# Issuing expert weights in another order: up weights of e+3 ahead of the down weights of e+1

## The diff under test

The refill of one expert is split in two functions. SyncE first issues the up weights of expert 2 (after up of 0); then, for each e, it issues the up weights of e+3 (after up of e+1) and after them the down weights of e+1 (after down of e). The counter of extra blocks on the down side becomes a register of its own. The last rounds are written out behind the loop. No other engine's code is touched.

```diff
+            downs = sp.alloc_register("sp_downs")
+            sp.reg_mov(downs, 0)
+
-            def refill(e, p):
+            def refill_up(e, p):
 
                 later = sp.value_load(flags[0:1, bass.ds(e * LATER, 1)], min_val=0, max_val=1)
                 with sp.If(later):
                     sp.reg_add(blocks, blocks, 1)
                     sp.wait_ge(sem("late_h_mm"), sp.snap(blocks))
                     sp.sem_inc(sem("late_released"), 1)
                 for r in range(KD // 2):
                     sp.wait_ge(sem("h_mm"), KD // 2 * e + (r + 1))
                     load_gu(e + 2, p, (r,))
-                refill_down(e, later)
-
-            def refill_down(e, later):
-
+
+            def refill_down(e):
+
+                later = sp.value_load(flags[0:1, bass.ds(e * LATER, 1)], min_val=0, max_val=1)
                 sp.wait_ge(sem("y_mm"), e + 1)
                 sp.sem_inc(sem("late_released"), 1)
                 with sp.If(later):
-                    sp.wait_ge(sem("late_y_mm"), sp.snap(blocks))
+                    sp.reg_add(downs, downs, 1)
+                    sp.wait_ge(sem("late_y_mm"), sp.snap(downs))
                     sp.sem_inc(sem("late_released"), 1)
                 load_dn(e + 1)
 
-            with expert_loop(sp, 0, E // 2 - 1) as i:
+            refill_up(0, 0)
+            with expert_loop(sp, 0, E // 2 - 2) as i:
                 for p in range(2):
-                    refill(2 * i + p, p)
+                    refill_up(2 * i + p + 1, 1 - p)
+                    refill_down(2 * i + p)
+            refill_up(E - 3, 1)
+            refill_down(E - 4)
+            refill_down(E - 3)
```

## The program it belongs to

```python
logits = (h @ router_w).astype(jnp.float32) + router_b.astype(jnp.float32)
top_logit, top_idx = lax.top_k(logits, TOP_K)          # TOP_K = 4 of 32 experts
gate = jax.nn.softmax(top_logit, axis=-1)
...
def expert_block(args):
    xe, e = args
    gu = xe @ w_gate_up[e] + b_gate_up[e]              # w_gate_up[e]: 1024 x 2048
    gt, up = jnp.split(gu, 2, axis=-1)
    gt = jnp.minimum(gt, SWIGLU_LIMIT)
    up = jnp.clip(up, -SWIGLU_LIMIT, SWIGLU_LIMIT)
    act = (up + 1.0) * (gt * jax.nn.sigmoid(SWIGLU_ALPHA * gt))
    return act @ w_down[e] + b_down[e]                 # w_down[e]: 1024 x 1024
```

## The kernel as it stood

| what | value |
|---|---|
| median of 3 runs | 1428.81 us (1428.18 to 1431.21) |
| the profiled execution's own time | 1429.73 us |
| its span | 1427.7 us |
| TensorE matmuls, busy | 1309.6 us (92%) |
| TensorE waits for down weights (line 1238) | 18.7 us |
| read from memory | 440.47 MB |
| transfer rate in the full slices of the expert loop | 427 to 431 GB/s |
| up weights, issue to landing, median | 28.8 us for each 2 MB part |
| down weights, issue to landing, median | 20.2 us for each 2 MB part |

### One profiled run, no edit

The page is one execution under the profiler, slowest core; times in us unless marked ns, Lnnn a source line. Parts: engine busy times, 40 slices in busy tenths (PEclk is TensorE's granted clock), DMA queues, the critical chain, the costliest instruction groups (busy, mean ns, idle before and its releaser), DMA issues.

```text
span 1427.7 us, 17975 instructions
## 1 busy us (share of the span) xinstructions
PE 1309.6 (92%) x6708; PEld 650.0 (46%) x6709; DVE 398.1 (28%) x964; ACT 187.2 (13%) x327; POOL 87.7 (6%) x68
## 2 busy tenths in 40 slices
PE   6997997996998999999998999999999999999986
PEld 4764665794554434344343434434433343343332
DVE  2498447445253111111111111111112111121111
ACT  2111153212021000110010001001000100001002
POOL 4402001006130000000000000000000000000000
PEclk9999999896998999999999999999999999999989
DMA  9658422014576399999999799999999999999971
GB/s 215 166 132 72 124 74 59 1 60 165 199 331 268 140 431 427 429 429 427 429 430 427 310 397 430 428 427 428 430 427 429 429 427 429 429 427 430 429 297 39
DMA packets 41346, 445.35 MB, mean 312 GB/s; under 512 B 5376, under 2 KB 6544, under 8 KB 16512
## 3 DMA queue, kind: packets, MB, share of 16 engines
q1 hardware_dynamic: 38224, 436.95, 76.1%
q0 software_dynamic: 2368, 5.82, 1.9%
q10 hardware_dynamic: 720, 2.12, 0.7%
HBM read 440.47 MB, written 4.39 MB: 312 GB/s over the span
## 4 chain that ended last, share of the span: by engine, by line
PE 64%; DMA 27%; DVE 4%; issue 2%; ACT 1%; SPq 1%; ACTq 0%; DVEq 0%
DMA arena<-in_w_down 24%; PE ps L1223 18%; PE ps L1238 12%; PE ps L875 9%; PE ps L1195 4%; PE ps L1245 3%; DMA arena<-in_w_main 3%; PE ps L1112 2%; PE ps L981 1%; PE ps L1105 1%; PE ps L1014 1%; PE ps L1005 1%; PE ps L1017 1%; PE ps L1218 1%; DVE arena L1435 1%
## 5 line engine op out<-in xcount | busy, mean ns | idle before, releaser
L1223 PE MATMUL ps<-arena 128*64 128x512 f32 (+1 forms) x2176 | 461.4, 594 | 0.0
L1223 PEld LDWEIGHTS ps<-arena 128*64 128x64 f32 (+1 forms) x2176 | 163.4, 136 | 277.2 <-issue 272.1
L1238 PE MATMUL ps<-arena 128*64 128x512 f32 x1024 | 228.9, 594 | 19.0 <-DMA arena<-in_w_down 18.7
L1754 DVE TENSOR_SCALAR arena<-ps 128x512 f32<-128x512 f32 (+1 forms) x34 | 23.5, 691 | 609.9 <-PE ps L1223 609.9
L875 PE MATMUL ps<-arena 128*128 128x320 f32 x576 | 162.2, 445 | 18.2 <-DMA arena<-in_w_main 12.6
L1238 PEld LDWEIGHTS ps<-arena 128*64 128x64 f32 x1024 | 76.5, 137 | 165.9 <-issue 126.0
L875 PEld LDWEIGHTS ps<-arena 128*128 128x128 f32 x576 | 112.5, 196 | 67.7 <-issue 24.0
L1195 PE MATMUL ps<-arena 128*128 128x128 bf16 (+3 forms) x1152 | 95.9, 221 | 1.7 <-issue 1.7
L1245 PE MATMUL ps<-arena 128*128 128x512 f32 (+1 forms) x204 | 84.6, 633 | 10.2 <-ACT arena L785 7.3
L779 ACT ACTIVATE arena<-arena 128x512 f32<-128x512 f32 x32 | 20.2, 630 | 534.4 <-DVE arena L1754 534.4
L1195 PEld LDWEIGHTS ps<-arena 128*128 128x128 bf16 (+1 forms) x1152 | 71.3, 98 | 37.6 <-issue 17.0
(11 more groups left out here) (303 smaller groups left out, 929.4 us busy)
## 6 DMA issues: line engine op xcount, KB each, us to landing
arena<-in_w_gate_up SPq DMA_DIRECT2D x128, 2048.0 KB, 28.8
arena<-in_w_down SPq DMA_DIRECT2D x64, 2048.0 KB, 20.2
arena<-in_w_main SPq DMA_DIRECT2D x40, 512.0 KB, 3.8
arena<-in_w_merge_out SPq DMA_DIRECT2D x1, 4096.0 KB, 13.0
arena<-in_w_conv_out POOLq DMA_DIRECT2D x1, 2048.0 KB, 9.8
arena<-in_w_delta_out SPq DMA_DIRECT2D x1, 2048.0 KB, 7.9
out_delta_s<-arena POOLq DMA_DIRECT2D x1, 2048.0 KB, 10.7
arena<-in_xT SPq DMA_DIRECT2D x1, 1280.0 KB, 6.3
```

The lines of the kernel that those rows point to most:

```text
L1223: m = pe.matmul(outs[q], tokens[:, k // 4, k % 4], w[:, k, q * 512:(q + 1) * 512], start=False, stop=(k == KD - 1))
L1238: m = pe.matmul(ps[SLOTS * c:SLOTS * (c + 1), 2, :], actT[:, k % 4, a:a + SLOTS], weights[:, k, c * 512:(c + 1) * 512], start=(k == 0), st ...
L1754: ts(tmp[0:n], gate, LIMIT, None, ALU.min).then_inc(clamped, 1)
```

## Forecast, written ahead of the run

The prediction took expert weight transfers to bound the kernel once routing is done. It summed 1428.8 + 2 (start) + 7 (expert 10) = 1437.8 us, between 1430.5 and 1444, with slower at 0.83.

## On the chip

The edit cost 0.81% of the run time.

With the change the kernel takes 1441.15 us (median; 1438.91 to 1442.06) against 1428.55 us before: a ratio of 1.0081, 95% interval 1.0059 to 1.0104. It is 12.6 us slower. The profiled execution took 1441.96 us, its span is 1440.0 us, 12.3 us more than before.

A forecast was written before the change was run, and what follows sets the result against it.

The forecast's parts named there:

- The bound: After routing, expert weight transfers set the pace: about 29.3 us per expert at 429 GB/s, against about 27.5 us for TensorE.
- The start: First experts: down weights land behind another 8.4 MB (19.6 us), but up weights of 3 start earlier; 2 us late.
- Expert 10: At its extra block the queue is empty from about 741 to 759.5 us, 18.3 us against 11.5; adds 7 us.
- The reason given for it: At expert 10: up weights of 11 went earlier; those of 12 await the extra up product, down weights of 10 behind.
- The end: Transfers set the pace up to the wait at 1341.84 us, so some 9 us last; the tail is TensorE's in both.
- The strongest way to the other side: Earlier transfers remove TensorE's 18.7 us of waits for down weights, ending near 1412 us; chance of faster 0.09.

## Afterwards

### Why the prediction was right

The forecast was slower, 1437.8 us; it is 1441.15. The main cause of the measured outcome: the new order puts another 8.4 MB of up weights ahead of each expert's down weights, which TensorE wants first. It costs in two places. At expert 10 TensorE stops for an extra block (32 more slots for an expert with more than 64 rows, with the same weights), and the queue then has nothing left to move: 6.1 us. At the start of the expert loop the earlier transfers pay back most of the 8.4 MB, but not all: 4.9 us. The other 1.3 of the span's 12.3 us lie ahead of the loop (0.7) and at the end (0.6). With the extra blocks left out of both kernels the two orders take 1390.2 and 1390.65 us, each known to about 4 us; with them 1428.55 and 1441.15. So most of the 12.6 us appears only together with the extra blocks.

- **The bound.** The forecast said that the transfers set the pace, 29.3 us for each expert. Between the down products of experts 9 and 29 the kernels without extra blocks took 587.3 us in either order, 29.36 us for each of 20 experts. The full slices moved 426 to 430 GB/s in the changed kernel and 427 to 431 before. That is close to the 435.2 GB/s that the Trainium skill (DMA: Bandwidth & Descriptors, "Where 436 GB/s comes from") gives as the ceiling of the ports into SBUF; the same section holds that reads from HBM are bound near 358 GB/s, and that is not what this core, running alone, shows.
- **The start: right in kind, too small.** The forecast said that the reordering costs 19.6 us of queue and that an earlier start pays back all but 2. It was all but 4.9 us from the up product of expert 1 to the down product of 9. With the early start alone taken away this stretch grew by another 16 us, from 275.2 to 291.2, so the repayment is real. The term that was mis-sized: the 2 us tacitly took the up product of expert 2 to start when it did before. It started 32.7 us after that of expert 1 instead of 28.4: TensorE's instruction stream paused (2.9 us more, see the last section), and the 32 matmuls after the pause took 1.3 us longer. That product frees the next buffer, so the queue ran partly dry at 500 to 520 us (357 and 362 GB/s, about 3 us).
- **Expert 10: right, by the right amount.** The forecast was 18.3 us of empty queue against 11.5, so 7 more. The stretch from the down product of 9 to that of 29 is 17.4 us over the steady 587.3 us after the change and 11.3 before, so 6.1 more, and the queue's gap, from about 747 to 764.7 us, fits that. A second execution of the order before, with SyncE's program alone altered, had 601.2 us where the first had 598.6, of which 1.7 us were TensorE's own pace, so the 6.1 is good to about 2 us. The queue stood at 0 GB/s from 750 to 760 us, where it had moved 431 GB/s from 740 to 760 us before.
- **The reason given for it: right for the larger part.** The forecast named two: the up weights of 11 had already gone, and SyncE holds the down weights of 10 behind its wait for the extra block. The second is the smaller. Where SyncE issued the down weights first at that expert, 1.1 of the 6.1 us came back (603.6 against 604.7 us), an estimated 2.7 if TensorE had run as fast there as in the changed kernel. Where the same hold was put into the order of before, the kernel took 1428.6 us against 1428.83, and the queue ran on at 428 GB/s during the hold. The rest is the order: at the stop, the new order has one buffer of 4.2 MB left to fill, about 10 us, until the extra block frees the next one, and the old order has 12.6 MB, about 29 us. With the down weights issued first the gap at the stop shrank to some 8 us, but the queue ran short again in the next 60 us, by some 9 us in all, because the next refills wait for products that TensorE computes only after the stop (the last of them for the up product of 12).
- **The end: right.** From the second half of the down product of 29 to the end, 86.5 us against 85.9, and in neither kernel does TensorE wait for weights in it. This is also why the loss at the start lasts. Without the extra blocks the same stretch is 58.0 us in the new order and 63.3 before. There the order of before still waits for the weights of expert 30 and the new order, which has fewer left to move, does not: 2.8 of the 5.3 us. Another 1.7 are the last down product at a lower granted clock, which may be chance. With the extra block of expert 30 no such wait is left to save, and nothing is given back. That it is this block, and not that of expert 10, was not tested by itself.
- **The strongest way to the other side** was that the earlier start takes away TensorE's 18.7 us of waits for down weights. It did not: they grew to 22.6 us. (Its time is also off: 1428.8 less 18.7 us is 1410.1, not 1412.)

### What to carry to other kernels

Where one queue feeds two kinds of buffer, the order in which buffers come free need not be the order in which the data is wanted; a transfer issued early goes ahead of one that is needed sooner, and while the queue is full this costs its whole length, once (here 20.8 us for 8.4 MB that take 19.6, with the early start taken away). An earlier start pays that back only while the queue would otherwise be empty. Before reordering, find the places where the consumer stops, and count how many bytes may be issued during the stop: that made half of the loss here (6.1 us), and the steady state none (587.3 us in either order without a stop).

### What the hardware showed that I had not expected

TensorE's instruction stream paused in the first pass of its expert loop while weights were streaming. In that pass, right after the down product of expert 0, it idled 3.23 us with nothing in the profile to wait for, and its next 32 matmuls took 4.03 us; before, with the queue empty at that moment, 0.35 us and 2.69 us. In the new order without extra blocks it was 3.02 and 3.79 us, and with the down weights issued first 2.69 and 3.95. With the changed program and only the early start taken away, so that the queue was empty at that moment again, there was no such idle time, and the 32 matmuls took 2.69 us. So the pause comes with the traffic, not with the program. The records of the DMA queues show one transfer of instructions (0.02 MB) between 494 and 495 us in the changed kernel, and TensorE's next matmul at 497.57, some 2.6 us after that transfer was over. The record doesn't say whose instructions they are, so that the pause is a load slowed by the weights is argued and not shown. It would fit what the Trainium skill says (Runtime: NRT & Kernel Launch, "Instruction fetch mechanics"): instructions come in blocks by DMA, and a branch out of the loaded blocks has to wait for one.

The granted clock fell with the pause: 0.88 in the window from 490 to 500 us and 0.95 in the next, against 1.00 in both before.
